# A diffusion block on one core: tokens turned two groups ahead of the row products instead of one

**Profile.** The page is one execution under the profiler, slowest core; times in us unless marked ns, Lnnn a source line. Parts: engine busy times, 40 slices in busy tenths (PEclk is TensorE's granted clock), DMA queues, the critical chain, the costliest instruction groups (busy, mean ns, idle before and its releaser), DMA issues.

```text
span 2377.7 us, 50649 instructions
## 1 busy us (share of the span) xinstructions
PE 2282.0 (96%) x22032; PEld 1940.2 (82%) x22032; DVE 1453.0 (61%) x3035; ACT 502.9 (21%) x785; POOL 44.0 (2%) x64
## 2 busy tenths in 40 slices
PE   7899999999999999999999999999997889999997
PEld 2799999988888888787888887877876777888886
DVE  4831111222677777776777777788888886665554
ACT  3611111111111112111111121111113334221221
POOL 0000000000000000000000000000000001000000
PEclk9999999999999999999999999999998999999999
DMA  7422223323333332323333323233425247433441
GB/s 285 155 89 74 78 87 96 95 79 109 99 99 116 97 117 92 121 83 117 99 119 98 112 92 121 88 125 112 123 64 200 111 180 277 167 143 145 172 164 53
DMA packets 215694, 288.64 MB, mean 121 GB/s; under 512 B 13610, under 2 KB 146866, under 8 KB 212146
## 3 DMA queue, kind: packets, MB, share of 16 engines
q1 hardware_dynamic: 128114, 172.28, 21.8%
q10 hardware_dynamic: 79728, 85.34, 10.3%
q0 software_dynamic: 7632, 27.79, 3.7%
HBM read 192.03 MB, written 93.33 MB: 120 GB/s over the span
## 4 chain that ended last, share of the span: by engine, by line
PE 87%; DVE 7%; DMA 3%; issue 1%; ACT 1%; SPq 1%; ACTq 0%; DVEq 0%
PE all_bank L61 25%; PE all_bank L63 23%; PE all_bank L62 23%; PE all_bank L1150 2%; PE all_bank L1151 2%; PE all_bank L1142 2%; PE all_bank L1096 2%; PE all_bank L1112 2%; PE all_bank L1125 1%; PE all_bank L1135 1%; DVE hidden_h_lo L369 1%; DMA tail_u<-piece_wave 1%; DMA head_query<-piece_query 1%; PE all_bank L744 1%; PE all_bank L727 1%
## 5 line engine op out<-in xcount | busy, mean ns | idle before, releaser
L61 PE MATMUL all_bank<-hidden_h_hi,head_hi 128*128 128x512 f32 x1184 | 492.4, 416 | 0.1
L63 PE MATMUL all_bank<-hidden_h_hi,head_lo 128*128 128x512 f32 x1184 | 466.6, 394 | 0.0
L62 PE MATMUL all_bank<-hidden_h_lo,head_hi 128*128 128x512 f32 x1184 | 464.4, 392 | 0.0
L61 PE MATMUL all_bank<-front_hi,hidden_h_hi 128*128 128x256 f32 x1024 | 291.9, 285 | 6.7 <-DVE hidden_h_lo L369 6.7
L62 PE MATMUL all_bank<-front_lo,hidden_h_hi 128*128 128x256 f32 x1024 | 288.5, 282 | 0.0
L63 PE MATMUL all_bank<-front_hi,hidden_h_lo 128*128 128x256 f32 x1024 | 288.5, 282 | 0.0
L1187 ACT ACTIVATE head_projected<-all_bank 128x512 f32<-128x512 f32 x148 | 88.4, 597 | 877.6 <-PE all_bank L63 877.6
L63 PEld LDWEIGHTS all_bank<-hidden_h_hi,head_lo 128*128 128x128 f32 x1184 | 223.3, 189 | 51.9
L61 PEld LDWEIGHTS all_bank<-hidden_h_hi,head_hi 128*128 128x128 f32 x1184 | 223.8, 189 | 45.2
L62 PEld LDWEIGHTS all_bank<-hidden_h_lo,head_hi 128*128 128x128 f32 x1184 | 224.2, 189 | 40.1 <-issue 0.3
L61 PEld LDWEIGHTS all_bank<-front_hi,hidden_h_hi 128*128 128x128 f32 x1024 | 197.5, 193 | 11.8 <-DVE hidden_h_lo L369 9.7
(11 more groups left out here) (232 smaller groups left out, 4063.4 us busy)
## 6 DMA issues: line engine op xcount, KB each, us to landing
head_raw<-in_w_in POOLq DMA_DIRECT2D x37, 512.0 KB, 4.9
head_value<-value_rows SPq DMA_DIRECT2D x64, 256.0 KB, 5.1
head_query<-piece_query SPq DMA_DIRECT2D x64, 256.0 KB, 6.6
head_out<-head_o ACTq DMA_DIRECT2D x64, 256.0 KB, 5.6
tail_o<-head_out SPq DMA_DIRECT2D x32, 512.0 KB, 5.4
front_raw<-in_w_in SPq DMA_DIRECT2D x17, 512.0 KB, 5.0
front_w_mod<-in_w_ada SPq DMA_DIRECT2D x8, 1024.0 KB, 13.9
front_stage<-in_x SPq DMA_DIRECT2D x16, 512.0 KB, 8.4
```

Source lines behind the costliest of these rows:

```text
L61: nc.tensor.matmul(out, st_hi, mv_hi, start=start, stop=False)
L62: nc.tensor.matmul(out, st_hi, mv_lo, start=False, stop=False)
L63: return nc.tensor.matmul(out, st_lo, mv_hi, start=False, stop=stop)
```

**Old kernel.**

| what | value |
|---|---|
| time, median of 3 runs | 2377.76 us (2377.36 to 2380.24) |
| time of the profiled execution | 2379.68 us |
| span of the profiled execution | 2377.7 us |
| TensorE busy, products | 2282.0 us (96%) |
| VectorE busy | 1453.0 us (61%) |
| ScalarE busy | 502.9 us (21%) |
| chain that ended last | PE 87%, DVE 7%, DMA 3%, issue 1%, ACT 1% |

**Task.**

```python
x = x + sincos_2d(length, d).astype(x.dtype)[None]        # x: (1, 2048, 1024)
shift, scale, gate = jnp.split(sc @ w_ada[l] + b_ada[l], 3, axis=-1)
shift_c, scale_c, gate_c = jnp.split(scc @ w_ada[l] + b_ada[l], 3, axis=-1)
hc = rmsnorm(ctx, norm_w[l]) * (1.0 + scale_c) + shift_c  # ctx: (1, 256, 1024)
s_f, s_b = context_final_states(hc, w_in[l], lbs[0, l], lbs[1, l])
hx = rmsnorm(x, norm_w[l]) * (1.0 + scale[:, None]) + shift[:, None]
out_x, _, _ = mix_stream(hx, w_in[l], lbs[0, l], lbs[1, l], s_f, s_b, ...)  # starts with p = hx @ w_in
x = x + gate[:, None] * out_x
return rmsnorm(x, final_norm_w)
```

**Patch.** TensorE turns group 1 right behind group 0, ahead of fills 0 and 1; each later group is turned ahead of the products of the group before it. ScalarE's list follows: each group is modulated ahead of the evictions that it stood behind.

```diff
@@ ScalarE's list
         modulate_rows(0)
         for t in range(4, 8):
             root(t)
+        modulate_rows(1)
         for f in range(2):
             evacuate_rows(0, 0, f)
-        modulate_rows(1)
         for t in range(8, 12):
             root(t)
+        modulate_rows(2)
         for f in range(2, 4):
             evacuate_rows(0, 0, f)
-        modulate_rows(2)
         for t in range(12, TILES):
             root(t)
+        modulate_rows(3)
         for f in range(4, 6):
             evacuate_rows(0, 0, f)
-        modulate_rows(3)
         modulate_context()
@@ TensorE's list
         turn_rows(0)
         pe.wait_ge(vec_added, 1)
-        for g in range(1, NG):
-            for f in (2 * g - 2, 2 * g - 1):
+        turn_rows(1)
+        for g in range(2, NG):
+            for f in (2 * g - 4, 2 * g - 3):
                 rows_fill(0, 0, f)
             turn_rows(g)
+        for f in (4, 5):
+            rows_fill(0, 0, f)
         turn_context()
         for f in range(6, 9):
             rows_fill(0, 0, f)
```

**Forecast.** TensorE was taken to bound the kernel nearly everywhere, without a gap after 116 us, so early delay reaches the end: 7.3 plus 11.5 plus about 3 us, 22 us in all, giving 2400 us, range 2388 to 2408.

**Effect.** Slower: a run takes 0.82% more time than it did.

| | before | after |
|---|---|---|
| time, median of 6 runs each | 2377.86 us (2376.97 to 2381.89) | 2398.4 us (2391.36 to 2406.84) |
| ratio to before | | 1.0082, 95% interval 1.0064 to 1.0099 |
| span of the profiled execution | 2377.7 us | 2389.4 us |
| TensorE turns group 0, first step | 44.55 us | 42.97 us |
| first product of fill 6 | 116.33 us | 134.76 us |

The account below looks back on a forecast made before the run.

Parts of the forecast that it names:

- this loop: Squares of tiles 8 to 11 stand behind evictions of fills 0 and 1, start at 83.4 us; TensorE waits for norms.
- The first wait: Ahead of group 1's turning: last norm at 64.55 us, fill 0 near 69, no product until then.
- The sum: Delay up to fill 6: 7.3 us, plus 11.5 for 96 products, plus about 3 for context turns: 22 us.
- Two terms that missed and cancelled: Per round: two fills 13.4 us, 20 products at 0.21 and 76 at 0.12; turning with its wait 4.4 us.
- The way to the other side: Products no longer creep behind splits, group 1's split starts earlier; with roots undelayed, near 2376 us; faster had chance 0.02.
- The step that failed there: Group 1's split starts 1.3 us earlier, 65.2 against 66.49 for its first modulation, ending near 2376 us without delayed roots.

Follow-up runs that it names:

- fill 0 first: Changed kernel with fill 0 put back ahead of the turning of group 1, roots still behind the evictions: 2395.3 us, ratio 1.0058.
- both edits: Changed kernel with ScalarE's squares and roots ahead of the evictions and fill 0 ahead of the turning of group 1: 2387.88 us, ratio 1.003.

**Why the prediction was right, and where its terms were off.**

The prediction was 2400 us, in a range of 2388 to 2408; the median is 2398.4, which is 0.82% above before (interval 0.64% to 0.99%).

**The main cause.** TensorE turns a group before it does the products of an older group, and ScalarE takes the squares of the next group only after it has evicted those products. So each round is serial: two fills, eviction, squares and roots, VectorE's norms, turning. In the changed kernel TensorE waited 31.2 us for norms between 44 and 140 us: 14.4 ahead of the turning of group 1, and 16.8 in the rounds behind it. With ScalarE's roots moved ahead of those evictions, and nothing else, the 16.8 us fell to 4.0, the stage from the first turn to the first product of fill 6 fell from 91.8 to 77.1 us (71.8 before the change), and the kernel took 2384.0 us, where the kernel before took 2380.8 beside it. With the new ScalarE list alone, and TensorE's list as before, the kernel took 2379.7 us, so ScalarE's order is no cause by itself. The prediction named this loop. The Trainium skill, "PSUM — Partial Sum Buffer", section "Engine vs sequencer instructions", calls ScalarE's and VectorE's queues strict FIFO; the trace agrees, as the squares of tile 8 start at 80.81 us, behind the eviction, though VectorE had coded that tile by 62.1 us.

**The rest of the cause.** 5.3 of the 20.0 us stay with the roots first. Turning the last group ahead of fills 4 and 5 leaves these behind the last turning: with the roots first it ended 64.2 us after the first turn, with 12.9 us of work between it and fill 6; before, it ended at 67.5, with 4.3 us between. The kernel before did those fills under VectorE's splits and norms, where TensorE was waiting anyway. This is read from the traces; no run put the two fills back alone.

**The first wait.** The prediction let the first product start near 69 us, TensorE doing none until then though group 0 was ready. It started at 68.35, but the turning of group 0 had begun 1.6 us earlier than before; counted from that begin it is 25.4 us, where 24.5 were predicted. This wait is not a cost by itself. With the roots first, putting fill 0 into the wait left the stage at 77.5 us; with the roots still behind the evictions it took 7.0 us off, because the first round of evictions came earlier.

**The sum.** Predicted: fill 4 starts 7.3 us later than fill 6 did before, 11.5 us for two fills, 3 for the context's turns: 22. Measured, from the first turn: 7.4 (79.1 against 71.8), 10.9 for two fills (122.11 to 133.01) and 1.75 for the context's turns: 20.0. The prediction took the whole of this for the end of the kernel because TensorE had no gap after 116 us. That holds to 604 us; from there to the end of the kernel before it stood idle for about 75 us in all, and the medians, 20.5 us apart, show only that the delay was not made up there.

**Two terms that missed and cancelled, by luck.** The prediction took the first 20 products of a round at the lower clock, 0.21 us each, and so 13.4 us for two fills. They ran at full speed, 68.35 to 79.70, 11.4 us. Instead the low clock fell on the wait and on the turning ahead of them. These are stretches of the changed kernel: from and to, length, busy us and instructions of PE, PEld (TensorE's weight loads), DVE, ACT and POOL, then the granted clock, the DMA share and GB/s:

```profile
57.00:63.00 6.00, 1.31 (x3) 0.43 (x3) 5.86 (x12) 3.04 (x7) 0.00 (x0) 0.50 0.97 370
63.00:68.00 5.00, 4.98 (x28) 4.98 (x29) 3.52 (x8) 4.17 (x6) 0.00 (x0) 0.59 1.03 401
68.00:80.00 12.00, 11.66 (x100) 11.46 (x98) 6.01 (x11) 2.96 (x5) 0.00 (x0) 1.00 0.35 112
```

TensorE was nearly idle from 57 to 63 us at a granted clock of 0.50 (1.2 GHz). It turned group 1 mostly at that level (0.59), and had 1.00 (2.4 GHz) for the products. The Trainium skill, "TensorE: Matmul & The Clock Gate", section "What's actually happening", says that the default state is the throttled one and that activity releases it; these rows agree. The turning, from the last norm to the first product, took 5.4, 5.8 and 6.2 us in the three rounds, where 4.4 was predicted. The clock is not all of it: in the third round ScalarE still had the squares of the context to do, and its first modulation began 1.6 us after the turning (117.56 against 115.96), where it was 0.5 us in the second. A round from fill 0 to fill 2 was predicted at 27.3 us and took 26.9 (68.35 to 95.24). Up to fill 4 the two pairs of fills took 4.1 us less than predicted and the three turnings 4.1 us more; that fill 4 came at 79.1 us from the first turn, as predicted (123.6 less 44.55), is the luck of these two.

**The way to the other side.** The prediction gave 2376 us if the roots were not delayed. The changed kernel with the roots moved ahead of the evictions took 2384.0, still 0.17% above before (interval 0.03% to 0.32%). The step that failed there counted only the earlier split and left out the two fills behind the last turning.

**What to carry to other kernels.**

Before one engine's list is reordered to look further ahead, follow each item that it now does later to the in-order lists of the others: an eviction put off on ScalarE holds up everything behind it, here the squares that feed the very step that was to come early. Work that an engine does while it must wait anyway is free; looking ahead may take such work out of the wait and put it behind the last wait, where it costs in full. The idle time of an engine that has work ready, here the 14.4 us of gaps ahead of group 1's turning, is worth nothing by itself: filling it helps only where that makes the chain behind it shorter.

**What was unexpected: a pause of 4 us far from the change.**

The profiled execution of the changed kernel is only 11.7 us longer than that of before, though it was 18.8 us behind when the heads stage began (first product of the first half of the queries at 623.3 against 604.5 us) and 11.4 behind at the last of these products (1798.1 against 1786.7). The chain of the kernel before has this row in between:

```profile
1072.88 4.38 issue
```

TensorE stands there for 4.38 us with nothing that the profile shows to wait for. Of the kernel before, in the stretches around it (columns as above):

```profile
1060.00:1080.00 20.00, 15.62 (x209) 13.56 (x208) 10.63 (x29) 2.74 (x4) 0.88 (x1) 0.90 0.51 152
1080.00:1100.00 20.00, 20.00 (x245) 15.45 (x245) 13.69 (x41) 2.85 (x4) 0.88 (x1) 0.93 0.21 67
```

The granted clock is 0.90 and 0.93 there; behind the pause the products of the fills take 0.43 us each until 1082.9, and 0.23 from then on, so the pause costs more than its length. Four of the six profiled executions have such a row between 1068 and 1085 us: before, and those with ScalarE's half alone (4.17 us), fill 0 first (4.16) and both edits (4.75). The changed kernel and the one with the roots alone do not. From the first to the last of the queries' products at that line the four took 1182.2 to 1185.0 us, the two 1174.8 and 1176.2. It is one place of the program: in all four the pause begins 468.2 to 468.5 us after the first of those products, in the kernel before behind 107 of them in a row. The changed kernel goes through the same place without one:

```profile
1071.53 1.35 PE all_bank L1096 x107
...
1090.40 1.38 PE all_bank L1099 x107
```

The first line is of the kernel before, just ahead of its pause at 1072.88, the second of the changed one, where the next product starts at 1091.79. The DMA engines are equally full in both (shares 1.03 from 1073 to 1077 us before, 1.05 from 1092 to 1096 after), so full DMA engines alone do not make the pause. What starts it, and whether it comes by kernel or by execution, is open; one execution of each was profiled. A reader who took the cost of the change from two spans alone would have found 12 us instead of 20.
